# Scaled layer inputs of blocks six to fifteen built with features on partitions

**Trace summary.** The page is one execution under the profiler, slowest core; times in us unless marked ns, Lnnn a source line. Parts: engine busy times, 40 slices in busy tenths (PEclk is TensorE's granted clock), DMA queues, the critical chain, the costliest instruction groups (busy, mean ns, idle before and its releaser), DMA issues.

```text
span 721.2 us, 16480 instructions; the slowest of 8 cores (716.4 to 721.2 us)
## 1 busy us (share of the span) xinstructions
PE 690.1 (96%) x6336; PEld 550.0 (76%) x6336; DVE 424.1 (59%) x686; ACT 277.3 (38%) x420; POOL 190.2 (26%) x194
## 2 busy tenths in 40 slices
PE   5688999999999999999999999999999999999995
PEld 2467888888888888868878768588586785886972
DVE  6578676667686665736543564354743646453645
ACT  3236534344444432345242533414533236233231
POOL 4112222222222221301241504314215042151321
PEclk9999999999999999999999999999999999999998
DMA  8999524269423241499991112131130120301222
GB/s 172 201 191 183 180 82 147 82 150 206 119 55 105 62 134 53 145 167 195 188 205 38 46 59 74 45 115 37 45 114 16 60 75 15 132 16 41 93 95 95
DMA packets 32366, 76.32 MB, mean 106 GB/s; under 512 B 4285, under 2 KB 6845, under 8 KB 32290
## 3 DMA queue, kind: packets, MB, share of 16 engines
q1 hardware_dynamic: 21278, 53.58, 23.8%
q0 software_dynamic: 11008, 21.69, 19.3%
q10 hardware_dynamic: 4, 0.01, 0.0%
HBM read 71.13 MB, written 17.56 MB: 123 GB/s over the span
## 4 chain that ended last, share of the span: by engine, by line
PE 90%; DMA 3%; DVE 3%; issue 2%; ACT 1%; POOL 0%; DVEq 0%; POOLq 0%; ACTq 0%
PE bigB L268 27%; PE bigA L268 26%; PE bigB L290 7%; PE bigA L290 7%; PE bigA L280 4%; PE bigB L280 3%; PE ps L331 2%; DMA wkv<-w_kv 2%; PE pk L343 2%; PE tp L354 1%; PE tp L298 1%; PE tp L507 1%; PE ps L484 1%; PE pk L498 1%; PE ps L486 1%
## 5 line engine op out<-in xcount | busy, mean ns | idle before, releaser
L268 PE MATMUL bigA<-hR,ws 128*128 128x256 bf16 x1312 | 150.0, 273 | 0.0
L268 PE MATMUL bigB<-hR,ws 128*128 128x256 bf16 x1248 | 142.6, 273 | 0.0
L268 PEld LDWEIGHTS bigA<-hR,ws 128*128 128x128 bf16 x1312 | 127.0, 98 | 15.9 <-issue 0.8
L268 PEld LDWEIGHTS bigB<-hR,ws 128*128 128x128 bf16 x1248 | 121.0, 98 | 15.5 <-issue 0.6
L1191 ACT ACTIVATE ra<-ps 128x1024 bf16<-128x1024 f32 x60 | 61.3, 1022 | 77.5 <-PE ps L331 77.5
L1436 POOL TENSOR_TENSOR ra<-r 128x256 bf16<-128x256 f32 x56 | 43.2, 801 | 139.3 <-DMA r<-r 139.3
L268 PE MATMUL bigB<-GR,ws 128*128 128x256 bf16 x544 | 62.2, 273 | 0.8 <-DVE lows L837 0.8
L268 PEld LDWEIGHTS bigB<-GR,ws 128*128 128x128 bf16 x544 | 52.8, 98 | 7.6 <-issue 1.3
L268 PE MATMUL bigA<-GR,ws 128*128 128x256 bf16 x480 | 54.8, 273 | 0.3 <-DVE GR L814 0.3
L268 PEld LDWEIGHTS bigA<-GR,ws 128*128 128x128 bf16 x480 | 46.7, 98 | 6.1 <-issue 0.6
L787 DVE TENSOR_TENSOR ra<-ra,maskF 128x1024 bf16<-128x1024 bf16 x60 | 43.9, 732 | 7.5 <-ACT ra L1191 7.4
(11 more groups left out here) (200 smaller groups left out, 1104.8 us busy)
## 6 DMA issues: line engine op xcount, KB each, us to landing
ws<-w_units POOLq DMA_DIRECT2D x16, 1024.0 KB, 21.6
x<-x SPq DMA_DIRECT2D x25, 512.0 KB, 3.7
r<-r SPq DMA_DIRECT2D x56, 128.0 KB, 2.3
out<-x SPq DMA_DIRECT2D x14, 512.0 KB, 2.7
yscr<-ys SPq DMA_DIRECT2D x16, 256.0 KB, 2.6
hscr<-hR SPq DMA_DIRECT2D x8, 512.0 KB, 5.3
hR<-hscr SPq DMA_DIRECT2D x8, 512.0 KB, 3.9
ys<-yscr SPq DMA_DIRECT2D x16, 256.0 KB, 2.9
```

Source lines behind the costliest of these rows:

```text
L268: m = e.matmul(p[:, c * 256:(c + 1) * 256], lhsT=w[:, k, c * 128:(c + 1) * 128], rhs=src[:, k, :], start=(k == 0), stop=(k == 7))
```

**Old kernel.**

- three runs: 722.94, 722.97, 830.53 us
- profiled execution, its own time: 723.05 us
- span of its slowest core (5): 721.2 us
- spans of the eight cores: 716.4 to 721.2 us
- TensorE matmul busy: 690.1 us (96% of the span)
- VectorE busy: 424.1 us (59%)
- ScalarE busy: 277.3 us (38%)
- GpSimd busy: 190.2 us (26%)
- TensorE on the chain that ended last: 90%

**Reference program.**

```python
h = x * rsqrt(mean(x * x, axis=-1) + 1e-5) * norm_w      # one factor per token, one per feature
proj = h @ w_in                                          # 7440 columns, split into:
# a_q a_k a_v a_gate   -> sliding-window attention (16 heads of 64), SiLU gate, @ w_a_proj -> y_a
# b_q b_k b_v b_gate b_low -> gated linear attention in chunks (4 heads), SiLU gate, @ w_b_proj -> y_b
merged = sigmoid(m_a) * y_a + sigmoid(m_b) * y_b
out = rms_norm(x + merged @ w_out, final_norm_w)
```

**Change tried.** A second copy of x, transposed on the host into blocks of (feature, token), is a new input `xf`. For blocks 6 to 15 the two `hT` and `h` are not run. Instead SyncE loads the block of `xf` (512 KB), GpSimd's queue writes the block's 128 token factors from one column of `small` to DRAM (`spread`) and reads them back as one row broadcast to all partitions (`spread_back`, after a wait for the write), and VectorE writes `hR` itself in eight operations of 128x128, each multiplying a piece of `xf` by the norm weight of its feature and the factor row (`h_feat`). The plain x of these blocks is still loaded for the square. One of the two buffers for `xf` is the memory of the state `S_f`, whose zeroing moves behind the last block.

```diff
+XF = 6
+    xf = din("xf", [NBLK, 128, D])
+    rscr = scratch("rscr", [NBLK, 128], F32)
+        XFT = [sb("xft", [128, 8, 128], F32)[:], S_f[:].rearrange("p h (a t) -> p (h a) t", a=2)]
+        RB = [sb("rb%d" % i, [128, 128], F32) for i in range(2)]
+        nwT = cst_sb[:, 24:32]
# TensorE and ScalarE
             def hT(j):
+                if j >= XF:
+                    return
...
             def Q(q):
+                if u == 0 and 2 * g >= XF:
+                    e.wait_ge(s["v_h"], 2 * g + 2)
# VectorE
+            def h_feat(j):
+                g, b = j // 2, j % 2
+                if g >= RING and b == 0:
+                    e.wait_ge(s["p_MA"], 2 * (g - RING) + 2)
+                    e.wait_ge(s["dhs%d" % (g % RING)], 16)
+                e.wait_ge(s["dxf%d" % b], 16 * ((j - XF) // 2 + 1))
+                e.wait_ge(s["drb%d" % b], 16 * ((j - XF) // 2 + 1))
+                for k in range(8):
+                    m = e.scalar_tensor_tensor(out=hr(g)[:, k, tok(b)], in0=XFT[b][:, k, :], scalar=nwT[:, k:k + 1], in1=RB[b][:],
+                                               op0=ALU.mult, op1=ALU.mult)
+                m.then_inc(s["v_h"], 1)
-            e.memset(S_f[:], 0.0)
...
-                    elif sl == 3 and 2 * g + 4 < NBLK:
+                    elif sl == 3 and 2 * g + 4 < XF:
                         h(2 * g + 4)
+                    elif sl == 5 and XF <= 2 * g + 4 < NBLK:
+                        h_feat(2 * g + 4)
...
-                    elif sl == 7 and 2 * g + 5 < NBLK:
+                    elif sl == 7 and 2 * g + 5 < XF:
                         h(2 * g + 5)
+                    elif sl == 1 and XF <= 2 * g + 3 < NBLK:
+                        h_feat(2 * g + 3)
+                        if 2 * g + 3 == NBLK - 1:
+                            e.wait_ge(s["v_h"], NBLK)
+                            e.memset(S_f[:], 0.0).then_inc(s["v_set"], 1)
# GpSimd
+            def spread(j):
+                c = j % 4
+                e.wait_ge(s["g_rs"], j + 1)
+                e.dma_start(out=rscr[j].unsqueeze(1), in_=small[:, 8 + c:9 + c]).then_inc(s["drs"], 16)
+            def spread_back(j):
+                b = j % 2
+                e.wait_ge(s["drs"], 16 * (j - XF + 1))
+                if j >= XF + 2:
+                    e.wait_ge(s["v_h"], j - 1)
+                e.dma_start(out=RB[b][:], in_=rscr[j:j + 1].partition_broadcast(128)).then_inc(s["drb%d" % b], 16)
...
                     rs(2 * g + 4)
+                if XF <= 2 * g + 4 < NBLK:
+                    spread(2 * g + 4)
+                    spread_back(2 * g + 4)
...
                         rs(2 * g + 5)
+                    if XF <= 2 * g + 5 < NBLK:
+                        spread(2 * g + 5)
                     rot_q(2 * g + 3)
+                    if XF <= 2 * g + 5 < NBLK:
+                        spread_back(2 * g + 5)
# SyncE
+            def xf_load(j):
+                b = j % 2
+                if j >= XF + 2:
+                    e.wait_ge(s["v_h"], j - 1)
+                e.dma_start(out=XFT[b].rearrange("p k t -> p (k t)"), in_=xf[j]).then_inc(s["dxf%d" % b], 16)
...
+                if XF <= 2 * g + 5 < NBLK:
+                    xf_load(2 * g + 5)
                 if not last:
                     swap_q(2 * g + 2)
                     swap_k(g + 1)
...
+                    if XF <= 2 * g + 6 < NBLK:
+                        xf_load(2 * g + 6)
```

More of the change, by code:

```diff
@@ L29 @@
 SEM_NAMES = (
-    "dx0 dx1 dx2 dconst dpos0 dpos1 dnw dgup dlate dlow dkv dqh0 dqh1 dtab dcs0 dcs1 dsw dswk dhs0 dhs1 dhs2 dhs3 dh0 dh1 dh2 dh3 "
+    "dx0 dx1 dx2 dconst dpos0 dpos1 dnw dgup dlate dlow dkv dqh0 dqh1 dtab dcs0 dcs1 dsw dswk dxf0 dxf1 drs drb0 drb1 dhs0 dhs1 dhs2 dhs3 dh0 dh1 dh2 dh3 "
     "dys0 dys1 dyl0 dyl1 dxb0 dxb1 dxb2 dxb3 dst0 dst1 "
@@ L105, in build @@
     x = din("x", [T, D])
+    xf = din("xf", [NBLK, 128, D])
     pos = din("pos", [2, 128, 512], I32)
-    cst = din("cst", [128, 24])
+    cst = din("cst", [128, 32])
     norm_w = din("norm_w", [128, D])
@@ L156, in build @@
         dec = sb("dec", [128, 2, 4, 4], F32)
-        cst_sb = sb("cst_sb", [128, 24], F32)
+        cst_sb = sb("cst_sb", [128, 32], F32)
         sinkexp = sb("sinkexp", [128, 16], F32)
@@ L900, in inc @@
                     e.wait_ge(s["g_S"], n)
+                elif n == 0:
+                    e.wait_ge(s["v_set"], 5)
                 S2 = S_f[:, 2 * pair:2 * pair + 2, :]
@@ L1176, in hT @@
             def hT(j):
+                if j >= XF:
+                    return
                 e.wait_ge(s["p_hT"], j + 1)
                 g, b = j // 2, j % 2
-                if g >= RING and b == 0:
-                    e.wait_ge(s["dhs%d" % (g % RING)], 16)
                 e.activation(out=hr(g)[:, :, tok(b)], in_=tp8, func=AF.Copy).then_inc(s["a_hT"], 1)
@@ L1419, in wload_q @@
                             ).then_inc(s["dqh%d" % u] if half else sw[("q", u)], 16)
+            def spread(j):
[8 more added lines that the diff above has]
+                e.dma_start(out=RB[b][:], in_=rscr[j:j + 1].partition_broadcast(128)).then_inc(s["drb%d" % b], 16)
             def rs(j):
                 e.wait_ge(s["v_var"], j + 1)
-                if j > 3:
+                if 3 < j < XF + 4:
                     e.wait_ge(s["v_h"], j - 3)
@@ L1577, in x_load @@
             def x_load(j):
-                if j > 2:
+                if j > XF + 2:
+                    e.wait_ge(s["a_sq"], j - 2)
+                elif j > 2:
                     e.wait_ge(s["v_h"], j - 2)
                 e.dma_start(out=X3[j % 3], in_=x[j * 128:(j + 1) * 128, :]).then_inc(s["dx%d" % (j % 3)], 16)
+            def xf_load(j):
[3 more added lines that the diff above has]
+                e.dma_start(out=XFT[b].rearrange("p k t -> p (k t)"), in_=xf[j]).then_inc(s["dxf%d" % b], 16)
             def cs_load(g):
@@ L1608, in h_store @@
             def h_store(g):
-                e.wait_ge(s["a_hT"], 2 * g + 2)
+                if 2 * g < XF:
+                    e.wait_ge(s["a_hT"], 2 * g + 2)
+                else:
+                    e.wait_ge(s["v_h"], 2 * g + 2)
                 e.dma_start(out=hscr[g], in_=hr(g).rearrange("p k t -> p (k t)")).then_inc(s["dhs%d" % (g % RING)], 16)
@@ L1777, in _in_maps @@
     sink_order = [r * 8 + 2 * qd + ab for qd in range(4) for r in range(2) for ab in range(2)]
-    cst = np.zeros((128, 24), f32)
+    cst = np.zeros((128, 32), f32)
     cst[:, 0:16] = sinks[sink_order][None, :]
@@ L1791, in _in_maps @@
     cst[98, 23] = -1
+    cst[:, 24:32] = np.asarray(norm_w, f32).reshape(8, 128).T
     low_cols = rows(w_in[:, O_LOW:O_LOW + 16])
@@ L1805, in _in_maps @@
         m["x"] = np.ascontiguousarray(np.asarray(x[b], f32))
+        m["xf"] = np.ascontiguousarray(m["x"].reshape(NBLK, 128, 8, 128).transpose(0, 3, 2, 1).reshape(NBLK, 128, D))
         p = np.asarray(positions[b], np.int32).reshape(4, 512)
```

**Forecast.** The prediction took TensorE, with no gaps to speak of in the first pass, to bound the kernel. 723.0 us less 4.5 for transposes plus 2 for block ten's wait gave 720.5 us, between 717.5 and 727.

**Outcome.** The kernel now needs 15.7% more time.

The changed kernel takes 835.5 to 837.8 us against 722.9 to 723.2 us: a ratio of 1.1573, with a 95% interval of 1.1554 to 1.1591, or about 114 us more. (Both kernels also have runs some 85 to 110 us longer in which the cores of one die are slowed; they are left out of every comparison here.) The profiled execution took 837.79 us; its slowest core, core 0, spans 836.2 us.

The account below looks back on a forecast made before the run.

Parts of the forecast that it names:

- the round trip: Factors through GpSimd's queue: the new chance for a real wait, estimated at 2 us lost once, behind two weight loads.
- The rival: VectorE, in order: each round trip 2.5 us late, TensorE loses that ten times, 25 us, 743 us; slower by over 2%: 0.07.
- The odd blocks' read-back: Second transfer, issued only after the rotation ending at 189.8 us, about 3.5 us before its use; should just do.
- Block ten and the weight loads: GpSimd's queue: factors ready about 161.1 us queue until about 173, `h_feat` due near 175; 2 us lost once.
- The 4.5 us of the transposes: TensorE, first pass: eight transposes hold it 0.45 us a block, so ten blocks give back 4.5 us at most.
- the predicted 1.7 to 3.4: VectorE: eight operations of 128 elements a block take 1.7 to 3.4 us, ahead of divisions and masks TensorE needs.
- the slack: VectorE: 0.88 us idle before the next large operation; masks come about a microsecond later, which nearly fits.

**Why the prediction was wrong.**

The forecast was 720.5 us, a small gain; the kernel takes 835.5 to 837.8 us, 15.7% more. The main cause is the write of the factors: 128 pieces of 4 bytes, one from each partition, into one run of 512 bytes in DRAM. With these pieces set 512 bytes apart, and every wait kept, the changed kernel took 753.9 us (1.0404 times the kernel before instead of 1.1573), so 84 of the 114 us go with the place of the pieces.

- **The step that failed: the round trip was priced as a queueing matter.** The prediction gave the write no duration of its own; it asked only whether it stood behind weight loads, and found one such case, 2 us. No row of the kernel before shows a write in 4-byte pieces to DRAM, and I took it to be light because it is small. In the changed kernel GpSimd waited 13.95 us for the first of them and 17.67 us for the one of block ten. Added to the kernel before with nothing waiting, the ten writes landed in 8.9 us at the median and cost 23 us on the slowest core; with the pieces 512 bytes apart they landed in 1.8 us and the kernel took 724.62 us against 722.42.
- **The write hurts whoever else has a transfer under way.** The prediction looked at GpSimd's queue alone. From 85 to 340 us, no 4 KB packet of SyncE's queue took over 2 us in the kernel before; with the ten writes added to it, 103 did, and with their pieces apart 2. In the changed kernel, packets of a row swap stood for up to 5.8 us during the first write. That the queues share the engines behind them is also what the Trainium skill states ("DMA: Bandwidth & Descriptors", Issuing engines are not separate DMA queues), and the trace agrees: SyncE needed 8.12 us to issue four swaps that took 2.37 us before. The Trainium skill also states (same page, Specifications) that below 512 bytes a transfer is a read-modify-write; the pieces set apart are just as small and landed in 1.8 us, so here it was not the smallness by itself but the sharing of the 512 bytes that counted.
- **The rival was named and priced too low.** The prediction's strongest way to a slower end was VectorE standing still in order, 2.5 us for each block, 25 us in all, ending at 743 us. That is the mechanism by which the delay became TensorE's: masks come late (7.85 us at the first block) and the clock is then granted at 0.51 for some microseconds, so that 32 matmuls take 5.72 us instead of 3.66. Each block lost about 11 us, not 2.5. Taken by itself, without waits, the same blockade was worth 23 us; with the waits, 84 more than the write in rows of its own.
- **The odd blocks' read-back was given too little time.** The prediction left it 3.5 us between its issue and its use and held that to be just enough. With the pieces 512 bytes apart the read-backs took 4.0 us at the median and VectorE stood still at all five odd blocks, 14.4 us in all; in the changed kernel they took 7.3 us, and VectorE stood still for 45.2 us there.
- **Block ten and the weight loads: right place, wrong size.** The prediction had 2 us lost once. With a write in 512-byte pieces two transfers met the loads, the read-back of block nine and the write of block ten, 12 us each, and VectorE then waited up to 8.5 us for a factor row. With the 4-byte pieces set apart, the kernel fell back by 11.7 us between the 22nd and the 28th of VectorE's 60 full-size masks, where these loads run, over a third of its loss.
- **The 4.5 us of the transposes were not gained.** The prediction had them back because TensorE no longer runs the transposes of ten blocks. With the factor rows loaded once and no round trip at all, the kernel was still 1.3% slower (interval 1.1% to 1.5%). Most of that does not belong to the changed kernel: 9.0 us were lost between the 8th and the 11th mask at a late row swap, where the changed kernel lost nothing, and why the swap was late in that run stays open. But from the 11th mask to the 58th, while the ten blocks were made without transposes, the run lost another 4.3 us instead of gaining. The eight operations took 2.2 us for seven of the ten blocks, inside the predicted 1.7 to 3.4, and up to 3.6, but the slack was thinner than read: TensorE waited nine times for a late mask, 5.8 us in all, more than the transposes had held it. That the two offset each other is what the sizes suggest; no run removed the eight operations alone.

In sum: 84 us go with the pieces that share 512 bytes. How the other 29 us or so split is an estimate from the lag of the masks in the runs with the pieces apart and without a round trip: of 32.1 us, 2.6 us stood there before the first factor row was used, some 4 us are what the run without a round trip lost after that point, and the 25 us left are the quick round trip with its waits, the weight loads among them.

**What to carry to other kernels.**

A transfer's bytes do not price it: look at the size of its pieces and at where neighbouring pieces land, and if no row of the profile has that form, treat its time as unknown and its harm to other queues as possible. When a wait grows and few bytes move at the same time, look at how long single packets take, and suspect a transfer that blocks, not one that is busy. A value that has to change from one per partition to one row is better kept away from 4-byte writes into one run of DRAM, and a wait for it should not stand, in order, ahead of work that the bottleneck needs.

**What the runs showed of the hardware.**

- A write of 128 pieces of 4 bytes took 8.9 us to land (median of ten) when the pieces were neighbours in DRAM and 1.8 us when they lay 512 bytes apart; both were 16 packets of 32 bytes. Spread over 127 steps the difference is 56 ns for each piece, an estimate; whether the pieces really go one after the other, and at which distance between 4 and 512 bytes the effect ends, was not tried.
- While it lasts, transfers of other queues are held up, those from SBUF to SBUF included: from the issue of a group of row swaps to the rotation that waits for it, 11.9 and 15.9 us passed with two such writes under way, 5.5 and 4.5 us with their pieces apart, and 5.6 and 4.5 us with no write at all. They do not stop altogether: at the first write of the changed kernel swaps moved 131 GB/s from 94 to 98 us, and the last of their packets took up to 5.8 us.
- The broadcast of one 512-byte DRAM row to 128 partitions, 64 KB, cost the kernel 0.2% in ten copies (interval 0.1% to 0.4%) when nothing waited for it, and landed in 4.5 us at the median.
